# Expert gate and up products in three passes of high and low parts, and the slot index work at the layer's end

### What does this kernel compute?

```python
def hierarchical_moe(h, w_rg, b_rg, w_re, b_re, w_gate, w_up, w_down):
    ...
    gate = (jax.nn.one_hot(grp[:, 0], N_EXPERT_GROUPS, dtype=F32)[:, :, None]
            * inner[:, None, :]).reshape(-1, N_EXPERTS)
    hid = jax.nn.silu(jnp.einsum('td,edf->tef', hf, w_gate)) * jnp.einsum('td,edf->tef', hf, w_up)
    y = jnp.einsum('tef,efd->td', hid * gate[..., None].astype(hid.dtype), w_down)
    return y.reshape(shape)
```

### Which lines change?

`gate_up` now multiplies with the rows stationary and 512 weight columns (gate and up side by side) moving, in the three passes of float32r parts: 8 chunks x 3 passes, 24 products of 128x128 by 128x512 instead of 32 float32 products of 128x128 by 128x128. For that ACT copies each gate and up block to a high part (`weights_hi`) and the turned rows too (`rows_hi`), DVE subtracts for the low parts (`weights_lo`, `rows_lo`). The hidden comes out with rows on partitions, so it is turned back by two transposes (`turn_hid`) and copied from PSUM by ACT (`hid_evac`). `down` is as before but runs one expert later. A gate or up slot of the ring is now freed when its low part is made (`moe_lo`), not when its products end. DVE's index work stands behind the second last expert instead of ahead of the second one.

```diff
             if r < 2:
-                return moe_gu, before + 1
-            if r >= 44:
-                return ((moe_gu, 16), (moe_gu, 16), (moe_dn, 15), (moe_dn, 16))[r - 44][0], \
-                    before + (16, 16, 15, 16)[r - 44]
+                return moe_lo, 2 * before + r + 1
+            if r == 47:
+                return moe_dn, before + NE
             q, s = divmod(r - 2, 3)
-            return (moe_dn, before + q + 1) if s == 2 else (moe_gu, before + q + 2)
+            return (moe_dn, before + q + 1) if s == 2 else (moe_lo, 2 * (before + q + 1) + s + 1)
...
+                def weights_hi(i, k, b):
+                    for m in range(2):
+                        slot_loaded(s, b + m, i)
+                        if k >= 2:
+                            s.wait_ge(moe_gu, i * 2 + (before + k - 1))
+                        s.activation(gu_h[k % 2][:, :, m * DE:(m + 1) * DE], ringslot(b + m, (DC, DE)), ACT.Copy)\
+                            .then_inc(moe_hi, 1)
+                def rows_hi(i, k):
+                    s.wait_ge(moe_tev, i * 2 + (before + k + 1))
...
+                    s.activation(wh[:, k % 2], xsT[:, k % 2], ACT.Copy).then_inc(moe_xh, 1)
...
                 with s.Fori(0, 6) as i:
-                    for k in range(2):
-                        silu(i, 3 + k)
-                        y_half(i, 2 + k)
+                    for k in (2, 3):
+                        weights_hi(i, k + 1, block_of(k + 1))
+                        silu(i, k)
+                        rows_hi(i, k + 2)
+                        y_half(i, k - 1)
+                        hid_evac(i, k)
...
+                def gate_up(i, k):
                     q = k % 2
-                    slot_loaded(pe, b, i)
-                    slot_loaded(pe, b + 1, i)
-                    pe.wait_ge(moe_tev, i * 2 + (before + k + 1))
-                    if k >= 1:
-                        pe.wait_ge(moe_hid, i * 2 + (before + k - 1))
-                    for f in range(4):
-                        w = ringslot(b + f // 2, (DC, DE))
-                        for c in range(DC):
-                            ins = pe.matmul(ps[:, 2 + q, f * SLOTS:(f + 1) * SLOTS],
-                                            w[:, c, (f % 2) * P:(f % 2 + 1) * P], xsT[:, q, c, :],
-                                            start=c == 0, stop=c == DC - 1)
+                    pe.wait_ge(moe_xl, i * 2 + (before + k + 1))
+                    pe.wait_ge(moe_lo, i * 4 + (2 * (before + k) + 2))
+                    if k >= 2:
+                        pe.wait_ge(moe_he, i * 2 + (before + k - 1))
+                    for c in range(DC):
+                        for x_, w_ in ((wh, gu_h[q]), (wh, gu_l[q]), (xs_l, gu_h[q])):
+                            ins = pe.matmul(ps[0:SLOTS, 2 + q, :], x_[:, q, c, :], w_[:, c, :],
...
+                with pe.Fori(0, 6) as i:
+                    for k in (2, 3):
+                        gate_up(i, k)
+                        turn_rows(i, k + 2)
+                        down(i, k - 1, down_of(k - 1))
+                        turn_hid(i, k)
...
+                def weights_lo(i, k, b):
...
+                    for m in range(2):
+                        e.wait_ge(moe_hi, i * 4 + (2 * (before + k) + m + 1))
...
+                        e.tensor_tensor(gu_l[k % 2][at], ringslot(b + m, (DC, DE)), plain(gu_h[k % 2][at]), ALU.subtract)\
+                            .then_inc(moe_lo, 1)
```

More of the change, by code:

```diff
@@ L274, in build @@
         hid = take(U, e1 + 4 * SLOTS, (2, 2, SLOTS))
+        sgt = take(U, e1, (2, DE))
         ye = take(U, e1 + 8 * SLOTS, (2, D))
@@ L842, in y_half @@
                         .then_inc(moe_ya, 1)
+                weights_hi(0, 0, block_of(0))
+                weights_hi(0, 1, block_of(1))
+                rows_hi(0, 0)
+                rows_hi(0, 1)
                 silu(0, 0)
-                for k in (1, 2):
-                    silu(0, k)
-                    y_half(0, k - 1)
-                with s.Fori(0, 6) as i:
-                    for k in range(2):
-                        silu(i, 3 + k)
-                        y_half(i, 2 + k)
+                rows_hi(0, 2)
+                hid_evac(0, 0)
+                weights_hi(0, 2, block_of(2))
+                silu(0, 1)
+                rows_hi(0, 3)
+                y_half(0, 0)
+                hid_evac(0, 1)
+                with s.Fori(0, 6) as i:
+                    for k in (2, 3):
[4 more added lines that the diff above has]
+                        hid_evac(i, k)
+                weights_hi(0, 15, block_of(15))
+                silu(0, 14)
+                y_half(0, 13)
+                hid_evac(0, 14)
                 silu(0, 15)
                 y_half(0, 14)
+                hid_evac(0, 15)
                 y_half(0, 15)
-                s.wait_ge(moe_tev, before + 1)
+                s.wait_ge(moe_idx, layer + 1)
                 n_ovf = s.value_load(ovf_i[0:1, 0:1], min_val=0, max_val=OVF)
@@ L862, in moe_a @@
                     s.wait_ge(moe_st0, 16 * (before + NE) // 2)
+                    for t in range(5):
+                        s.dma_start(xn[0:rows_of(t), t].rearrange("p c f -> p (c f)"),
+                                    h_dram[t * P:t * P + rows_of(t), :]).then_inc(o["ld"], 16)
                     with s.Fori(0, OVF) as t:
@@ L1159, in down @@
                     slot_loaded(pe, b, i)
[L1160 to L1164, removed]
+                    pe.wait_ge(moe_he, i * 2 + (before + k + 1))
+                    if not (isinstance(i, int) and k < 2):
                         pe.wait_ge(moe_ya, i * 2 + (before + max(k - 1, 0)))
@@ L1579, in moe_v, with block_of @@
                     .then_inc(moe_at, 1)
+                base = MOE0 if layer == 0 else MOE1
+                def block_of(k):
+                    return base + (3 * k - 1 if k else 0)
                 e.wait_ge(moe_tab, layer + 1)
@@ L1593, in evac_rows, with hidden, y_half @@
                                     ALU.mult).then_inc(moe_tev, 1)
+                def hidden(i, k):
+                    q = k % 2
+                    e.wait_ge(moe_silu, i * 2 + (before + k + 1))
+                    e.tensor_tensor(hidtok[0:SLOTS, q], sgt[0:SLOTS, q], ps[0:SLOTS, 2 + q, DE:2 * DE], ALU.mult)\
+                        .then_inc(moe_hid, 1)
+                def y_half(i, k):
+                    e.wait_ge(moe_dn, i * 2 + (before + k + 1))
+                    e.wait_ge((moe_st0, moe_st1)[k % 2], i * 16 + (8 * before + k // 2 * 16))
+                    e.tensor_copy(ye[0:SLOTS, k % 2, 512:1024], ps[0:SLOTS, 5 + 2 * (k % 2), :]).then_inc(moe_yv, 1)
+                weights_lo(0, 0, block_of(0))
                 evac_rows(0, 0)
+                rows_lo(0, 0)
                 evac_rows(0, 1)
+                rows_lo(0, 1)
+                weights_lo(0, 1, block_of(1))
+                hidden(0, 0)
+                evac_rows(0, 2)
+                rows_lo(0, 2)
+                weights_lo(0, 2, block_of(2))
+                hidden(0, 1)
+                evac_rows(0, 3)
+                rows_lo(0, 3)
+                y_half(0, 0)
+                with e.Fori(0, 6) as i:
+                    for k in (2, 3):
+                        weights_lo(i, k + 1, block_of(k + 1))
+                        hidden(i, k)
+                        evac_rows(i, k + 2)
+                        rows_lo(i, k + 2)
+                        y_half(i, k - 1)
+                weights_lo(0, 15, block_of(15))
+                hidden(0, 14)
+                y_half(0, 13)
                 link(e, e.tensor_scalar(R["ov"], cnt, float(SLOTS), None, ALU.is_gt))
```

112 lines of the change are left out of this document (60 added, 52 removed).

### What does the profiler show before the change?

How to read it: one execution, slowest core, us unless ns; L and a number is a source line. 1 busy time by engine, 2 the same in 40 slices (tenths; PEclk the granted TensorE clock), 3 DMA queues, 4 the chain that set the end, 5 groups by cost and what they waited for, 6 DMA issues and landing times. The chain is left out here.

```text
span 1518.8 us, 22623 instructions
## 1 busy us (share of the span) xinstructions
PE 1261.9 (83%) x8971; PEld 1110.3 (73%) x8971; DVE 614.5 (40%) x1183; ACT 439.4 (29%) x1018; POOL 169.0 (11%) x127
## 2 busy tenths in 40 slices
PE   1799999997899966999942998857998985899990
PEld 1799999996899955888831998844334975788870
DVE  2412123239622243122116369869666333321215
ACT  4423244442321140000006443326544240000002
POOL 0100000005000001010011025553000001000103
PEclk9899999998999956999985999976998975999995
DMA  8432222220223222899982246663344121599965
GB/s 244 173 100 83 83 93 92 88 88 14 87 90 105 84 84 72 308 348 345 340 279 82 61 163 233 211 230 112 111 168 165 57 100 39 183 350 345 333 244 196
DMA packets 109858, 250.07 MB, mean 165 GB/s; under 512 B 12646, under 2 KB 71294, under 8 KB 101582
## 3 DMA queue, kind: packets, MB, share of 16 engines
q1 hardware_dynamic: 89344, 218.25, 40.9%
q0 software_dynamic: 9296, 24.75, 4.6%
q10 hardware_dynamic: 11142, 6.02, 1.5%
HBM read 225.50 MB, written 31.75 MB: 169 GB/s over the span
## 5 line engine op out<-in xcount | busy, mean ns | idle before, releaser
L1000 PE MATMUL ps<-hT_parts,wh 128*128 128x260 f32 x1280 | 366.9, 287 | 0.0
L1152 PEld LDWEIGHTS ps<-U,ring 128*128 128x128 f32 x2048 | 240.6, 197 | 30.5 <-issue 17.0
L1152 PE MATMUL ps<-U,ring 128*128 128x128 f32 x2048 | 241.4, 280 | 15.9 <-DVE slot_i L1616 13.1
L1000 PEld LDWEIGHTS ps<-hT_parts,wh 128*128 128x128 f32 x1280 | 246.5, 193 | 0.0
L998 PE MATMUL ps<-x_parts,wh 128*128 128x260 f32 x768 | 220.0, 286 | 8.7 <-ACTq L765 7.9
L999 PE MATMUL ps<-x_parts,ring_parts 128*128 128x260 f32 x768 | 217.7, 283 | 0.0
L1381 DVE TENSOR_TENSOR ring_parts<-ring,wh 128x1024 fp32r<-128x1024 f32 x80 | 97.9, 1225 | 248.5 <-ACT wh L726 248.5
L998 PE MATMUL ps<-V_parts,wh 128*128 128x260 f32 x512 | 147.9, 289 | 7.4 <-DVE U_parts L1497 4.4
L998 PEld LDWEIGHTS ps<-x_parts,wh 128*128 128x128 f32 x768 | 145.7, 190 | 9.1 <-ACTq L765 8.0
L999 PE MATMUL ps<-V_parts,ring_parts 128*128 128x260 f32 x512 | 146.8, 287 | 0.0
L999 PEld LDWEIGHTS ps<-x_parts,ring_parts 128*128 128x128 f32 x768 | 145.7, 190 | 0.0
(11 more groups left out here) (259 smaller groups left out, 1730.7 us busy)
## 6 DMA issues: line engine op xcount, KB each, us to landing
ring<-in_w_e_gate SPq DMA_DIRECT2D x32, 1024.0 KB, 6.5
ring<-in_w_e_up SPq DMA_DIRECT2D x32, 1024.0 KB, 9.7
ring<-in_w_e_down SPq DMA_DIRECT2D x32, 1024.0 KB, 9.0
ring<-in_w_uv SPq DMA_DIRECT2D x24, 1024.0 KB, 5.5
slots_dram<-U SPq DMA_DIRECT2D x32, 512.0 KB, 9.5
ring<-in_cache_k SPq DMA_DIRECT2D x32, 512.0 KB, 4.5
ring<-in_cache_v SPq DMA_DIRECT2D x32, 512.0 KB, 5.2
ring<-in_w_gmlp_o SPq DMA_DIRECT2D x12, 1024.0 KB, 4.9
```

Source lines behind the costliest of these rows:

```text
L1000: ins = pe.matmul(to, wh[:, chunk % 2, c, :], rhs_l(c, half), start=False, stop=last and c == DC - 1)
L1152: ins = pe.matmul(ps[:, 2 + q, f * SLOTS:(f + 1) * SLOTS], w[:, c, (f % 2) * P:(f % 2 + 1) * P], xsT[:, q, c, :], start=c == 0, stop=c == ...
```

### How long did it take before?

| | us |
|---|---|
| median of three runs (1520.44 to 1521.61) | 1520.92 |
| the profiled execution | 1521.02 |
| its span | 1518.8 |
| PE busy, share of the span | 1261.9, 83% |
| DVE busy | 614.5, 40% |
| ACT busy | 439.4, 29% |
| layer 0, from the first transposes of gathered rows to the gather of results | 210.2 |
| layer 1, the same | 200.8 |

### Did it help?

The kernel now needs 3.1% less time.

The changed kernel takes 1474.64 us (median of four runs, 1472.09 to 1477.50) against 1521.26 for the kernel before on the same chip: ratio 0.9694, 95% interval 0.9673 to 0.9715. The forecast was 1485 with a range of 1472 to 1503. The profiled execution took 1472.09 us, 48.9 less than the 1521.02 of before, with a span of 1470.2 us. Lines are those of the changed kernel: L1198 the three-pass products, L1186 `turn_rows`, L1221 `down`, L1207 `turn_hid`, L847 `weights_hi`, L1659 `weights_lo`, L1679 `hidden`, L646 the gather of an expert's rows.

The account below looks back on a forecast made before the run. PE was taken to bound the kernel before, then the ring (10.55 us) and transfers (10.9), mean period 10.8. Gains 2 x 17.3 + 0.9 + 0.6 = 36.1 us; 1521.0 - 36.1 = 1484.9, rounded 1485, range 1472 to 1503.

Parts of the forecast that it names:

- The products: PE's gate_up in the expert loop: 24 products of 512 columns at 224 ns, 5.37 us in place of 7.14.
- PE's path: PE's work per expert in the loop: 5.37 + 0.87 + 3.44 + 0.22 = 9.90 us.
- The rival of the float32 rate: In gate_up, 512-column products run at 430 ns each, PE's path 14.85 us, time 1590; chance 0.02.
- the clock: Rival: PE's waits at turn_hid lower its clock in the expert loop; at a mean of 0.75, 1547 us; chance 0.05.
- The ring: ACT and DVE in written order in the expert loop: 10.55 us per turn, over PE's 9.90; binding alone, chance 0.15.
- The transfers: DMA limit in the expert loop: 10.9 us per expert, mean period 10.8; as a rival binding harder, 1502, chance 0.18.
- The mechanism I had named: SP issues gate and up behind an earlier expert's store, some 9 us ahead; up needs 9.7 us to land.
- The start: Each layer's start: first product some 2 us later than before, expert 2's product at 606.1, 8.8 us earlier.
- the sentence that the subtraction goes into the wait for the gather at no cost: At the start, DVE puts expert 0's weights_lo (4.66 us) into the gather wait, until 581.9, for free.
- DVE held up by the gather: Rival: POOL's gather stretches DVE's two-input instructions, 0.95 us in each ring, period 11.5, 1503 us; chance 0.06.
- The end: After the last product: index work nearly covered; 0.9 us gained in layer 0, set by transfers, and 0.6 in layer 1.
- PE still the bound: Case in the expert loop where PE's 9.90 us sets the period: 1.55 us less per expert.

Follow-up runs that it names:

- two_pass: The kernel sp_order without the third pass (low rows by high weights), 16 products per expert in place of 24; 1459.86 us in one run.
- ring_plus: The kernel sp_order with ACT's copy of the rows made twice; 1495.12 us in one run.
- sp_order: The changed kernel with SP asking for gate and up blocks one expert sooner, ahead of the store that waits for both y_half; 1468.8 us.
- index_early: The changed kernel with DVE's index work put back at the layer's start; 1495.63 us, ratio to before 0.9841.

### Why the prediction came out as it did

**The products: right in kind, 0.19 low.** 24 of them take 5.56 us, forecast 5.37 with an upper bound of 5.61; they follow each other 0.228 us apart, where 0.224 was taken from the earlier trace rows, and the first of a group takes 0.32. `turn_hid` takes 0.14, not 0.22. PE's path is 10.01 against 9.90. The rival of the float32 rate (430 ns a product) is out, and so is the clock: it is 1.00 in both windows of the changed kernel's loops, where PE is idle for 2.7 of 134 us and not at all.

**The ring: the mis-sized term.** This is the step that failed. I added the durations of seven steps and eight hand-overs of 0.04 to 10.55 and let it bind. The durations themselves were right: 1.914 us for `weights_hi` (forecast 1.96) and 2.29 for `weights_lo`. But on one engine an instruction that does not wait starts before the one ahead of it has ended in the profile: the two subtractions take 4.41 from start to the next start, not 4.58; `hidden` 0.33, not 0.42; `rows_hi` 0.97, not 1.05; `y_half` 0.47, not 0.60; `hid_evac` 0.27, not 0.39. Of the eight hand-overs only the two between engines cost anything (0.13 from ACT to DVE, 0.03 back). two_pass and ring_plus show the ring at 9.7, so PE stays the bound.

**The transfers: the second mis-sized term.** 10.9 came from scaling 341 GB/s at share 0.95 up to 1.0. The share does not measure what is left: it is 0.95 at 341 GB/s, 0.98 at 365 (ring_plus), 0.98 at 380, 1.01 at 398 (sp_order) and 401 (two_pass). Why the share is high at the lower rates is open; no run tells it apart. The mechanism I had named, blocks issued some 9 us ahead and up blocks that land late, was there, but it cost 4.4 us in layer 0 and almost nothing in layer 1, in place of 0.25 us per expert. The Trainium skill (DMA: Bandwidth & Descriptors, Where 436 GB/s comes from) lets the HBM side bind at about 358 GB/s; the 401 GB/s of two_pass, with stores and gathers among them, are above it and below its single-core table's 425.

**The start: 3 us too good.** From the first turned rows on every step came as forecast: 5.63 us on to the first product (forecast 5.62), 8.84 to the second (9.0), 10.01 to the third (9.9). What failed is the sentence that the subtraction goes into the wait for the gather at no cost. It is running when POOL's gather instruction starts and holds that up (1.1 us), and when it ends it releases two loads of 1 MB, whose bytes move beside the gathered rows (2.1 us). Those loads were a consequence of the moved work that I did not follow.

**DVE held up by the gather: out, in the direction that was argued.** L1659 takes 2282 to 2356 ns in all 64 instructions; POOL's gather L646 takes 984 to 2854, median 1860. POOL pays, and only where nobody waits for POOL is that free. The price is a wait for the subtraction's end: of the 32 gathers 23 start while a subtraction is running, and 22 of these end 0.86 to 0.99 us after it has ended, as the second one above does (579.89 + 1.82 is 0.89 after 580.82, the end of the pair of subtractions). The one that started 0.03 us into a subtraction, and the nine that started with none running, took 0.98 or 0.99. The Trainium skill (SBUF — State Buffer, Who interferes with whom) has such a subtraction contend with GpSimd instructions that read SBUF, and infers that it does not hold up descriptor generation. Here it does hold up the gather instruction; whether in reading `idx_i` or in making descriptors is not shown.

**The end: right in layer 1, 1.4 off in layer 0.** With S the start of the last product, `hidden` of expert 15 starts behind the index work at S + 8.8 (forecast 8.95) and the last `turn_hid` at S + 9.2. In index_early, without that work there, PE comes to the same `turn_hid` at S + 9.0 in layer 1, as `down` of expert 14 lasts that long; the move is covered. Layer 0's end is bound by the six blocks, as said, but lasts 28.5 and not 27.1.

So "faster" was right for the reasons of start and products, and the 36 us fell short of 47 because the ring and the transfers were taken to bind, where both lie below PE. The case that came true, PE still the bound, was priced (1.55 less per expert) but got no chance of its own. That the time still fell into the range is in part luck: with the loops alone put right the forecast would have been 1484.9 - 18.0 = 1466.9, below the 1472, and the 6.1 us lost at the starts and the 1.4 at the end of layer 0 brought it back.

### What carries over to other kernels?

Sum a chain on one engine from start to start of such instructions, not from their durations: seven steps came to 10.23 here in place of 9.74, and to 10.55 with hand-overs that mostly cost nothing, enough to name the wrong bound. A high DMA share is no limit by itself; look at how long ahead of its use a block is requested, and in an in-order queue put no load behind a store that waits for the end of the pipe. Work that is moved into an idle engine's wait has followers: ask which semaphores its end releases, and what those transfers then run beside.

### What did the hardware show that was not expected?

The same 3.9 MB per expert moved at 341 to 401 GB/s with the DMA share only between 0.95 and 1.01. POOL's gather instruction, 0.98 to 1.10 us by itself, took up to 2.85 us when a DVE subtraction of two SBUF inputs was already running: it ended 0.86 to 0.99 us after the subtraction did, while that stayed at 2.28 to 2.36. And instructions that follow each other on ACT or DVE overlap by about 0.1 us in the profile, so that the sum of their durations is longer than the time they take.
